# Earlier request for the first weights, stores on another queue, another order at the router, half-size loads at both ends of a weight stream

## The chip, the cores and the metric

One core of a Trainium2 chip. The metric is the time of one execution on the device, in microseconds (us), the median of three runs.

## The reference, cut to what matters

One layer of an encoder on 384 tokens (256 of a prompt, 128 of eight samples), all in float32:

```
z  = rmsnorm(x, g1) @ w_in                      # 1024 x 4420: pool input, q, k, v, indexer, two gates
x += (sig(gate_pool) * (pool(u) @ w_branch_pool)
      + sig(gate_attn) * (sparse_attention(q, k, v, indexer) @ w_branch_attn)) @ w_out
h  = rmsnorm(x, g2)
top 4 of 32 experts by h @ w_router + b_router; gates = softmax of the four
x += sum over the four:  gate * (swiglu(h @ w_gate_up[e] + b_gate_up[e]) @ w_down[e] + b_down[e])
also out: the new k, v, indexer keys, and the last rows of the pool input
```

The experts' weights are 32 x 12.6 MB = 402.7 MB, and all of them are read once.

## The kernel before

The 384 tokens are three tiles of 128. A prologue computes z in nine blocks of columns (`z_tile`), whose weights come through a ring of 1 MB units filled by SyncE's DMA queue; between the blocks TensorE does the work of the indexer and of attention. Then come the branches, `w_out`, and the router: a rank of every token at each of its experts is counted with matmuls against `ustrict` and `ones`, and `pick` (one-hot) gathers up to 64 tokens of each expert into `xT`. The experts are done two at a time, in 16 turns; a turn has 12 loads of weights, 2 MB each, one for each expert in each of six steps: four of gate-up (`j`), two of down. The loads go into nine slots (eight after the first lap), nine are asked for ahead of the first turn, and each further load waits until TensorE has used a slot (`unit_used`). A turn's `combine` adds the rows of the turn before it into x; after the last turn the six tiles of x are stored.

Of the kernel before, what the change touches and what calls it, by code (L numbers as in the profile page):

```python
# [14 lines left out]
P = 128  # L15
# [43 lines left out]
LAST_BANKS = (6, 7, 0, 1, 2, 3)  # L59

# [57 lines left out]
def build(nc, I, O):  # L118
    keep = ExitStack()
    with keep:  # L120
# [152 lines left out]
        gates_ready, wr_scaled = sem("gates_ready"), sem("wr_scaled")  # L273
# [7 lines left out]
        last_in = [sem(f"last_in{q}") for q in range(4)]  # L281
# [22 lines left out]
        def place(k, first):  # L304

            return k if first and k <= DEPTH else (k - 1) % DEPTH

# [25 lines left out]
        def _(sp):  # L333
# [31 lines left out]
            sp.wait_ge(x_in[NT - 1], 16)  # L365
            for k in range(6):
                fill_z(k)
            fill_cache(KC_U, "cache_k")
            fill_z(6)
            fill_cache(VC_U, "cache_v")  # L370
# [10 lines left out]
            def source(k, group, rows=4, row=0):  # L381

                b, j, a = STREAM[k]
                if j < GU_STEPS:
                    return bass.AP(gu_t, group * (4 * D * 2 * FF) + ((2 * b + a) * (D * 2 * FF) + 2 * j * 2 * FF),
                                   [[KC * 2 * FF, P], [1, SCOL]])
                return bass.AP(dn_t, group * (4 * FF * D) + ((2 * b + a) * (FF * D) + (j - GU_STEPS) * (FF // 2) * D + row * D),
                               [[4 * D, P], [1, rows * D]])
# [19 lines left out]
            for k in range(DEPTH + 1, LOADS):  # L408
                sp.wait_ge(unit_used, k - DEPTH if k <= 2 * DEPTH else k - DEPTH + 1)
                load(k, 0, True)  # L410
# [6 lines left out]
            for k in range(LOADS - 2):  # L417
                sp.wait_ge(unit_used, turns * LOADS + (LOADS + k - DEPTH + 1))
                load(k, PAIRS_E // 2 - 1, False)
            sp.wait_ge(unit_used, turns * LOADS + (2 * LOADS - DEPTH))  # L420
            for piece in range(2):
                for a in range(2):
                    k = LOADS - 2 + a
                    sp.dma_start(slot_of(k, False)[:, piece * 2 * D:(piece + 1) * 2 * D],
                                 source(k, PAIRS_E // 2 - 1, 2, 2 * piece)).then_inc(last_in[2 * piece + a], 16)
# [12 lines left out]
        def _(pool):  # L438
# [3 lines left out]
            pool.wait_ge(x_in[NT - 1], 16)  # L442
# [59 lines left out]
        def _(act):  # L502
# [62 lines left out]
            z_evict(0, 0)  # L565
            cache_keys_out(0)
            z_evict(0, 1)
            cache_keys_out(1)
            z_evict(0, 2)
            act.wait_ge(pe_small, 3)  # L570
            A.activation(bvec[:], bank[7][0:H, 0:NREL], ACT.Copy).then_inc(small_out, 1)
            z_evict(1, 0)
# [32 lines left out]
            act.wait_ge(z_out, NT * 4)  # L605
            act.wait_ge(qk_ready, NT)
            act.dma_start(O[2][0, 0].rearrange("(t p) h d -> p t (h d)", p=P), zqk[:, 0:2, 512:]).then_inc(kout, 16)
            act.dma_start(O[6][0].rearrange("b s h d -> (b s) (h d)"), zqk[:, 2, 512:]).then_inc(kout, 16)
            act.dma_start(O[3][0, 0].rearrange("(t p) h d -> p t (h d)", p=P), zv[:, 0:2, :]).then_inc(out_sem_a, 16)
            act.dma_start(O[7][0].rearrange("b s h d -> (b s) (h d)"), zv[:, 2, :]).then_inc(out_sem_a, 16)  # L610
            act.dma_start(O[4][0, 0].rearrange("(t p) d -> p t d", p=P), zi[:, 0:2, 256:320]).then_inc(out_sem_a, 16)
            act.dma_start(O[8][0].rearrange("b s d -> (b s) d"), zi[:, 2, 256:320]).then_inc(out_sem_a, 16)
            act.wait_ge(score_ready, NT)
            act.dma_start(wpool[:], I["w_pool"][0].rearrange("g c d -> c g d")).then_inc(wpool_in, 16)

# [25 lines left out]
            act.wait_ge(z_out, NT * 5)  # L641
            act.dma_start(O[5][0, 0], zu[P - HIST:P, 1, :]).then_inc(kout, 16)
            for b in range(DEC_B):
                act.dma_start(O[9][0, b], zu[DEC_S * b + 1:DEC_S * (b + 1), 2, :]).then_inc(kout, 16)
# [25 lines left out]
            z_evict(5, 1)  # L670
            cache_turned_out(0)
# [48 lines left out]
            for t in range(NT):  # L720
# [4 lines left out]
            act.wait_ge(bgu_turned, 1)  # L725
            A.activation(bguT[:, :, :].rearrange("p e c -> p c e"),
                         bank[5][:, :].rearrange("p (c e) -> p c e", c=16), ACT.Copy).then_inc(bgu_out, 1)
# [14 lines left out]

            for half in range(2):
                gathered_out(0, half)
            act.wait_ge(gt_turned, 1)
            A.activation(back[0:E, :, :], bank[2][0:E, 0:TOK].rearrange("e (t q) -> e t q", t=NT), ACT.Copy).then_inc(back_ready, 1)
# [43 lines left out]
        def _(dve):  # L790
# [228 lines left out]
            lg, ex, sel, eq, pre = (rt[:, m, :] for m in range(5))  # L1019
            dve.wait_ge(h2_ready, NT)  # L1020
# [27 lines left out]
            dve.wait_ge(sel_ready, 1)  # L1048
            dve.wait_ge(rank_done, 1)
# [28 lines left out]
            step(V.tensor_reduce(need, bank[0][:, 128:128 + E], AX.X, ALU.max))  # L1078
# [66 lines left out]
        def _(pe):  # L1145
# [38 lines left out]
            z_tile(0, 0)  # L1184
            pe.wait_ge(idx_in, 16)
            cache_keys(0)
            z_tile(0, 1)
            cache_keys(1)
            z_tile(0, 2)
# [3 lines left out]
            z_tile(1, 0)  # L1193
# [267 lines left out]
            def route(t):  # L1461

                pe.wait_ge(x1t_a, t + 1)
                pe.wait_ge(x1t_v, t + 1)
                for c in range(KC):
                    last = T.matmul(bank[4][:, t * E:(t + 1) * E], x1T[t][:, c, :], wr[:, c, :],  # L1466
                                    start=(c == 0), stop=(c == KC - 1))
                last.then_inc(route_done, 1)
# [11 lines left out]
            route(0)  # L1480
# [5 lines left out]
            pe.wait_ge(x1_ready, 4)  # L1486
            turn_x1(1)
            out_tile(5)
            route(1)
            turn_x1(2)  # L1490
            route(2)

# [3 lines left out]
            for t in range(NT):  # L1496
                for s in range(t):
                    T.matmul(bank[0][:, t * E:(t + 1) * E], ones, sel[:, s * E:(s + 1) * E], start=(s == 0), stop=False)
                last = T.matmul(bank[0][:, t * E:(t + 1) * E], ustrict, sel[:, t * E:(t + 1) * E], start=(t == 0), stop=True)
            last.then_inc(rank_done, 1)  # L1500
# [12 lines left out]
            for t in range(NT):  # L1513
                last = T.matmul(bank[0][:, 128:128 + E], ones, sel[:, t * E:(t + 1) * E], start=(t == 0), stop=(t == NT - 1))
            last.then_inc(count_done, 1)
            pe.wait_ge(gates_ready, 1)
            for t in range(NT):
                last = T.transpose(bank[2][0:E, t * P:(t + 1) * P], gate[:, t, :], ident)
            last.then_inc(gt_turned, 1)

            def turn(it, lap, b, first, final):
# [5 lines left out]
                def unit_ready(k):  # L1527

                    q = place(k, first)
                    pe.wait_ge(slot_in[q], 16 if first and k <= DEPTH else (it * 3 + (3 * lap + (k - 1) // DEPTH + 1)) * 16)  # L1530

                def combine():

                    pe.wait_ge(xt_ready, nth(2, 2))
                    pe.wait_ge(rows_ready, nth(2, 2))
                    for q in range(6):
                        t, h = divmod(q, 2)
                        if q >= 4:
                            pe.wait_ge(y_added, nth(6, q - 3))
                        T.matmul(bank[4 + (q + 2) % 4][:, :], back[:, t, :], y[:, 512 * h:512 * h + 512],  # L1540
                                 start=True, stop=True).then_inc(y_part, 1)
# [8 lines left out]
                pe.wait_ge(back_ready, nth(1, 1))  # L1550
                if first and b == 0:
                    pe.wait_ge(bgu_out, 1)
                    pe.wait_ge(route_ready, 1)
                for j in range(GU_STEPS):
# [3 lines left out]
                    for a in range(2):  # L1558
                        unit_ready(k + a)
                    for r in range(2):  # L1560
                        w = 2 * j + r
                        for n in range(4) if w < KC - 1 else (0, 2, 1, 3):
                            for a in range(2):
                                last = T.matmul(bank[n][64 * a:64 * a + 64, :], xT[:, w, 64 * a:64 * a + 64],  # L1564
                                                slot_of(k + a, first)[:, 2 * FF * r + 512 * n:2 * FF * r + 512 * n + 512],
                                                start=(w == 0), stop=(w == KC - 1))
                            if w == KC - 1:
                                last.then_inc(gu_done, 1)
                                if n == 1:
                                    pe.wait_ge(gu_copied_a, nth(3, 1))  # L1570
                                    turn_back(0)
                    if j < GU_STEPS - 1:
                        last.then_inc(unit_used, 2)
                    if j == 0:
                        combine()
# [15 lines left out]
                for h in range(2):  # L1591
# [6 lines left out]
                    for c in range(4):  # L1598
                        if split and c % 2 == 0:
                            for a in range(2):  # L1600
                                pe.wait_ge(last_in[c + a], 16)
# [62 lines left out]
```

## Time and profile before

| | |
|---|---|
| time, median of three runs | 1299.76 us (1299.4 to 1304.86) |
| profiled execution: time, span | 1297.61 us, 1295.8 us |
| TensorE matmul busy | 1240.2 us (96%) |
| VectorE, ScalarE, GpSimd busy | 329.3, 175.4, 35.3 us |
| HBM read | 439.24 MB |
| GB/s in slices 9 to 14 of 40 (0 is the first, 32.4 us each) | 357, 184, 183, 424, 395, 429 |
| GB/s in slices 14 to 38, in 39 | 427 to 429, 238 |

The span is cut in 40 equal slices; the first turn of the experts begins in slice 11. The end of a matmul is modelled, so a busy TensorE is not one at its peak, and it can be busy while the loads set the pace. In the chain of waits below, a line `PE bank L1564` is a stretch of gate-up matmuls, L1604 of down matmuls, L1174 of z, L1506 of the gather; `DMA` is the time from a transfer's issue to its landing, and `ACTq` the issue of a DMA by ScalarE's queue.

### The profile page before, as it was taken

How to read it: one execution, taken by the hardware profiler on the slowest of the kernel's cores; microseconds unless marked ns; L12 is line 12 of the kernel's file. 1: busy time of each engine (PE TensorE's matmuls, PEld its weight loads, DVE VectorE, ACT ScalarE, POOL GpSimd, SP SyncE). 2: the span in 40 equal slices, each digit the busy share in tenths (PEclk: the TensorE clock that was granted, in tenths of full speed). 3: DMA queues.
4: the chain of work that ended last, by engine and by line, in shares of the span. 5: the costliest groups of instructions: out<-in, count | busy, mean ns of one | idle time of the engine just before them, and what ended most of it. 6: DMA issues, size and time to landing. Idle time of an engine off the chain costs nothing.

```text
span 1295.8 us, 14239 instructions
## 1 busy us (share of the span) xinstructions
PE 1240.2 (96%) x5815; PEld 565.4 (44%) x5815; DVE 329.3 (25%) x592; ACT 175.4 (14%) x352; POOL 35.3 (3%) x39
## 2 busy tenths in 40 slices
PE   6998999999899999999999999999999999999998
PEld 3454556444554344443434434343434344343433
DVE  0185404021322123221212322121212222121213
ACT  2121424001201010010101001010101011010101
POOL 3102020000000000000000000000000000000000
PEclk9999999999899999999999999999999999999999
DMA  8324233328449999999999999999999999999995
GB/s 296 110 100 145 84 107 130 137 87 357 184 183 424 395 429 428 428 427 428 428 428 428 427 428 428 429 429 428 429 429 428 428 429 429 428 428 428 427 428 238
DMA packets 46417, 443.28 MB, mean 342 GB/s; under 512 B 5012, under 2 KB 6828, under 8 KB 21007
## 3 DMA queue, kind: packets, MB, share of 16 engines
q1 hardware_dynamic: 42080, 434.93, 80.5%
q10 hardware_dynamic: 3006, 4.87, 1.1%
q0 software_dynamic: 1296, 2.99, 0.7%
q8 instruction: 25, 0.41, 0.1%
q14 instruction: 10, 0.07, 0.0%
HBM read 439.24 MB, written 3.53 MB: 342 GB/s over the span
## 4 chain that ended last, share of the span: by engine, by line
PE 74%; DMA 23%; issue 1%; DVE 1%; ACTq 0%; SPq 0%; ACT 0%; PEldq 0%; DVEq 0%
PE bank L1564 19%; PE bank L1604 17%; PE bank L1174 14%; DMA ring<-in_w_gate_up 11%; DMA near<-in_w_gate_up 11%; PE bank L1506 7%; PE bank L1449 3%; PE bank L1402 3%; PE bank L1547 3%; PE bank L1540 2%; DMA ring<-in_w_in 1%; PE bank L1613 1%; DMA x<-in_x_sample 0%; PE bank L1466 0%; PE bank L1626 0%
## 5 line engine op out<-in xcount | busy, mean ns | idle before, releaser
L1564 PE MATMUL bank<-near,xT 128*64 128x512 f32 x1280 | 448.2, 598 | 23.3 <-DMA near<-in_w_gate_up 9.7
L1564 PE MATMUL bank<-ring,xT 128*64 128x512 f32 x768 | 335.3, 599 | 7.5 <-PE bank L1604 5.8
L1564 PEld LDWEIGHTS bank<-near,xT 128*64 128x64 f32 x1280 | 138.0, 137 | 234.2 <-issue 230.9
L1604 PE MATMUL bank<-near,aT 128*64 128x512 f32 x656 | 226.6, 595 | 1.8 <-DVE aT L1123 1.8
L1174 PE MATMUL bank<-ring,hT 128*128 128x512 f32 (+1 forms) x432 | 185.7, 586 | 5.5 <-DMA ring<-in_w_in 5.5
L1604 PE MATMUL bank<-ring,aT 128*64 128x512 f32 x368 | 162.8, 595 | 0.0
L1065 DVE TENSOR_TENSOR x<-x,bank 128x512 f32<-128x512 f32 x102 | 70.1, 688 | 363.8 <-PE bank L1540 362.5
L1564 PEld LDWEIGHTS bank<-ring,xT 128*64 128x64 f32 x768 | 100.8, 138 | 86.6 <-issue 84.4
L1174 PEld LDWEIGHTS bank<-ring,hT 128*128 128x128 f32 x432 | 81.7, 193 | 98.2 <-issue 94.0
L1604 PEld LDWEIGHTS bank<-near,aT 128*64 128x64 f32 x656 | 68.4, 137 | 105.6 <-issue 102.6
L758 ACT ACTIVATE gu<-bank 128x512 f32<-128x512 f32 x48 | 28.7, 597 | 549.0 <-PE bank L1564 549.0
L1506 PE MATMUL bank<-pick,h 128*128 128x128 f32 x768 | 93.7, 280 | 1.0 <-DVE pick L1055 1.0
L1506 PEld LDWEIGHTS bank<-pick,h 128*128 128x128 f32 x768 | 91.2, 197 | 1.2 <-DVE pick L1055 1.2
L1540 PE MATMUL bank<-y,back 128*128 128x512 f32 x192 | 86.7, 601 | 0.0
L1106 DVE COPY gu<-bank 128x512 f32<-128x512 f32 x16 | 11.1, 692 | 297.0 <-PE bank L1564 297.0
L1604 PEld LDWEIGHTS bank<-ring,aT 128*64 128x64 f32 x368 | 48.5, 137 | 28.8 <-issue 28.0
L1540 PEld LDWEIGHTS bank<-y,back 128*128 128x128 f32 x192 | 35.2, 190 | 51.2 <-issue 51.2
L1547 PEld LDWEIGHTS bank<-cst,gu 128*128 128x128 f32 x256 | 34.3, 208 | 26.0 <-issue 26.0
L1449 PE MATMUL bank<-ring,mixT 128*128 128x512 f32 x96 | 43.6, 612 | 0.0
L1547 PE MATMUL bank<-cst,gu 128*128 128x128 f32 x256 | 41.6, 296 | 0.0
L769 ACT ACTIVATE y<-bank 128x512 f32<-128x512 f32 x31 | 18.5, 597 | 94.8 <-PE bank L1604 94.8
L1449 PEld LDWEIGHTS bank<-ring,mixT 128*128 128x128 f32 x96 | 18.6, 196 | 22.6 <-issue 22.6
(254 smaller groups left out, 658.5 us busy)
## 6 DMA issues: line engine op xcount, KB each, us to landing
near<-in_w_gate_up SPq DMA_DIRECT2D x80, 2048.0 KB, 24.0
ring<-in_w_gate_up SPq DMA_DIRECT2D x48, 2048.0 KB, 25.0
near<-in_w_down SPq DMA_DIRECT2D x40, 2048.0 KB, 23.3
ring<-in_w_down SPq DMA_DIRECT2D x22, 2048.0 KB, 26.0
ring<-in_w_in SPq DMA_DIRECT2D x16, 1024.0 KB, 7.5
ring<-in_w_out SPq DMA_DIRECT2D x4, 1024.0 KB, 6.8
ring<-in_cache_k SPq DMA_DIRECT2D x2, 1024.0 KB, 8.7
ring<-in_cache_v SPq DMA_DIRECT2D x2, 1024.0 KB, 7.3
```

The source lines that it names most:

```text
L758: A.activation(gu[:, 512 * q:512 * q + 512], bank[q][:, :], ACT.Copy).then_inc(gu_copied_a, 1)
L769: A.activation(y[:, 512 * q:512 * q + 512], bank[4 + q][:, :], ACT.Copy).then_inc(rows_ready, 1)
L1065: V.tensor_tensor(x[:, t, 512 * h:512 * h + 512], x[:, t, 512 * h:512 * h + 512], bank[b][:, :], ALU.add).then_inc(done, 1)
L1174: last = T.matmul(z_bank(k, t)[:, 0:w], hT[:, c, t * P:(t + 1) * P], ring[:, (u + c // 4) % RING, (c % 4) * w:(c % 4 + 1) * w], start=(c = ...
L1402: last = T.matmul(bank[b][:, :], src[:, c, t * P:(t + 1) * P], ring[:, (u0 + c // 2) % RING, o:o + 512], start=(c == 0), stop=(c == 3))
L1449: last = T.matmul(bank[WO_BANKS[m]][:, :], mixT[:, c, t * P:(t + 1) * P], ring[:, (WO_U + c // 2) % RING, o:o + 512], start=(c == 0), stop ...
L1506: last = T.matmul(bank[6 + half][:, c * P:(c + 1) * P], h2[:, t, (4 * half + c) * P:(4 * half + c + 1) * P], pick[:, t, :, :].rearrange("p ...
L1540: T.matmul(bank[4 + (q + 2) % 4][:, :], back[:, t, :], y[:, 512 * h:512 * h + 512], start=True, stop=True).then_inc(y_part, 1)
L1547: last = T.transpose(bank[q][:, c * P:(c + 1) * P], gu[:, c0:c0 + 509:4], ident)
L1564: last = T.matmul(bank[n][64 * a:64 * a + 64, :], xT[:, w, 64 * a:64 * a + 64], slot_of(k + a, first)[:, 2 * FF * r + 512 * n:2 * FF * r + ...
L1604: last = T.matmul(bank[4 + n][64 * a:64 * a + 64, :], aT[:, 4 * h + c, 64 * a:64 * a + 64], slot_of(k + a, first)[:, D * c + 512 * n:D * c ...
L1613: last = T.transpose(bank[2][:, t * P:(t + 1) * P], pickg[:, t, :, :].rearrange("p a s -> p (a s)"), ident)
```

## The change

The first fills of `w_in` wait for the first tile of x instead of the third, and GpSimd's small loads wait for the second unit of `w_in`; the three tiles of block 0 of z run one after the other. Stores of k, v, indexer keys and pool rows move from ScalarE's queue to SyncE's, and the load of `w_pool` comes later on ScalarE's. At the router the transposes of the gate-up biases go behind the last router matmul, and the second tile's router matmuls are cut in two around the transposes of the third. The ranks are counted in two matmuls over all three tiles, with the sums of earlier tiles made by VectorE, in place of six. The counts, the turned gates and the waits for `route_ready` go from ahead of the first turn to behind its first step, and `combine` from behind step 0 to behind step 1 of every turn. The first two refills come in halves, the first halves when one of the two rows of step 0 is used. In the last turn loads 18, 19, 22 and 23 come in halves; before, 22 and 23 did.

```diff
 LAST_BANKS = (6, 7, 0, 1, 2, 3)
+LAST_SPLIT = (18, 19, 22, 23)
...
-        last_in = [sem(f"last_in{q}") for q in range(4)]
+        last_in = [sem(f"last_in{q}") for q in range(8)]
+        row_used = sem("row_used")
...
+        def last_of(k, part):
+            return 4 * (k // 20) + 2 * part + k % 2
         def slot_of(k, first):
...
-            sp.wait_ge(x_in[NT - 1], 16)
+            sp.wait_ge(x_in[0], 16)
             for k in range(6):
                 fill_z(k)
+            sp.wait_ge(z_out, NT * 4)
+            sp.wait_ge(qk_ready, NT)
+            sp.dma_start(O[2][0, 0].rearrange("(t p) h d -> p t (h d)", p=P), zqk[:, 0:2, 512:]).then_inc(kout, 16)
+            sp.dma_start(O[6][0].rearrange("b s h d -> (b s) (h d)"), zqk[:, 2, 512:]).then_inc(kout, 16)
+            sp.dma_start(O[4][0, 0].rearrange("(t p) d -> p t d", p=P), zi[:, 0:2, 256:320]).then_inc(out_sem_a, 16)
+            sp.dma_start(O[8][0].rearrange("b s d -> (b s) d"), zi[:, 2, 256:320]).then_inc(out_sem_a, 16)
+            sp.dma_start(O[3][0, 0].rearrange("(t p) h d -> p t (h d)", p=P), zv[:, 0:2, :]).then_inc(out_sem_a, 16)
+            sp.dma_start(O[7][0].rearrange("b s h d -> (b s) (h d)"), zv[:, 2, :]).then_inc(out_sem_a, 16)
             fill_cache(KC_U, "cache_k")
             fill_z(6)
+            sp.wait_ge(z_out, NT * 5)
+            sp.dma_start(O[5][0, 0], zu[P - HIST:P, 1, :]).then_inc(kout, 16)
+            for b in range(DEC_B):
+                sp.dma_start(O[9][0, b], zu[DEC_S * b + 1:DEC_S * (b + 1), 2, :]).then_inc(kout, 16)
             fill_cache(VC_U, "cache_v")
...
-            def source(k, group, rows=4, row=0):
+            def source(k, group, part=0, size=SCOL):
...
                 if j < GU_STEPS:
-                    return bass.AP(gu_t, group * (4 * D * 2 * FF) + ((2 * b + a) * (D * 2 * FF) + 2 * j * 2 * FF),
-                                   [[KC * 2 * FF, P], [1, SCOL]])
-                return bass.AP(dn_t, group * (4 * FF * D) + ((2 * b + a) * (FF * D) + (j - GU_STEPS) * (FF // 2) * D + row * D),
-                               [[4 * D, P], [1, rows * D]])
+                    return bass.AP(gu_t, group * (4 * D * 2 * FF) + ((2 * b + a) * (D * 2 * FF) + 2 * j * 2 * FF + part * size),
+                                   [[KC * 2 * FF, P], [1, size]])
+                return bass.AP(dn_t, group * (4 * FF * D) + ((2 * b + a) * (FF * D) + (j - GU_STEPS) * (FF // 2) * D + part * size),
+                               [[4 * D, P], [1, size]])
+            def load_part(k, group, first, part, arrival):
+                size = SCOL // 2
+                sp.dma_start(slot_of(k, first)[:, part * size:(part + 1) * size], source(k, group, part, size)).then_inc(arrival, 16)
...
                 load(k, 0, True)
-            for k in range(DEPTH + 1, LOADS):
+            for part in range(2):
+                if part == 0:
+                    sp.wait_ge(row_used, 1)
+                else:
+                    sp.wait_ge(unit_used, 2)
+                for k in (DEPTH + 1, DEPTH + 2):
+                    load_part(k, 0, True, part, slot_in[place(k, True)])
+            for k in range(DEPTH + 3, LOADS):
                 sp.wait_ge(unit_used, k - DEPTH if k <= 2 * DEPTH else k - DEPTH + 1)
...
                     load(k, (i + 1) % (PAIRS_E // 2), False)
-            for k in range(LOADS - 2):
+            for k in range(LOADS):
+                if k in LAST_SPLIT and k % 2 == 0:
+                    continue
                 sp.wait_ge(unit_used, turns * LOADS + (LOADS + k - DEPTH + 1))
-                load(k, PAIRS_E // 2 - 1, False)
-            sp.wait_ge(unit_used, turns * LOADS + (2 * LOADS - DEPTH))
-            for piece in range(2):
-                for a in range(2):
-                    k = LOADS - 2 + a
-                    sp.dma_start(slot_of(k, False)[:, piece * 2 * D:(piece + 1) * 2 * D],
-                                 source(k, PAIRS_E // 2 - 1, 2, 2 * piece)).then_inc(last_in[2 * piece + a], 16)
+                if k not in LAST_SPLIT:
+                    load(k, PAIRS_E // 2 - 1, False)
+                else:
+                    for part in range(2):
+                        for a in range(2):
+                            load_part(k - 1 + a, PAIRS_E // 2 - 1, False, part, last_in[last_of(k - 1 + a, part)])
...
-            pool.wait_ge(x_in[NT - 1], 16)
+            pool.wait_ge(unit_in[1], 16)
             pool.dma_start(ikc[:], I["cache_idx_k"][0].rearrange("b s d -> s b d")).then_inc(idx_in, 16)
...
-            z_evict(0, 0)
+            for t in range(NT):
+                z_evict(0, t)
             cache_keys_out(0)
-            z_evict(0, 1)
             cache_keys_out(1)
-            z_evict(0, 2)
+            z_evict(1, 0)
             act.wait_ge(pe_small, 3)
             A.activation(bvec[:], bank[7][0:H, 0:NREL], ACT.Copy).then_inc(small_out, 1)
-            z_evict(1, 0)
...
-            act.wait_ge(z_out, NT * 4)
-            act.wait_ge(qk_ready, NT)
-            act.dma_start(O[2][0, 0].rearrange("(t p) h d -> p t (h d)", p=P), zqk[:, 0:2, 512:]).then_inc(kout, 16)
-            act.dma_start(O[6][0].rearrange("b s h d -> (b s) (h d)"), zqk[:, 2, 512:]).then_inc(kout, 16)
-            act.dma_start(O[3][0, 0].rearrange("(t p) h d -> p t (h d)", p=P), zv[:, 0:2, :]).then_inc(out_sem_a, 16)
-            act.dma_start(O[7][0].rearrange("b s h d -> (b s) (h d)"), zv[:, 2, :]).then_inc(out_sem_a, 16)
-            act.dma_start(O[4][0, 0].rearrange("(t p) d -> p t d", p=P), zi[:, 0:2, 256:320]).then_inc(out_sem_a, 16)
-            act.dma_start(O[8][0].rearrange("b s d -> (b s) d"), zi[:, 2, 256:320]).then_inc(out_sem_a, 16)
-            act.wait_ge(score_ready, NT)
-            act.dma_start(wpool[:], I["w_pool"][0].rearrange("g c d -> c g d")).then_inc(wpool_in, 16)
             for m in range(0, 8, 2):
...
-            act.wait_ge(z_out, NT * 5)
-            act.dma_start(O[5][0, 0], zu[P - HIST:P, 1, :]).then_inc(kout, 16)
-            for b in range(DEC_B):
-                act.dma_start(O[9][0, b], zu[DEC_S * b + 1:DEC_S * (b + 1), 2, :]).then_inc(kout, 16)
...
             z_evict(5, 1)
+            act.dma_start(wpool[:], I["w_pool"][0].rearrange("g c d -> c g d")).then_inc(wpool_in, 16)
             cache_turned_out(0)
...
             second_sum(1)
-            act.wait_ge(bgu_turned, 1)
-            A.activation(bguT[:, :, :].rearrange("p e c -> p c e"),
-                         bank[5][:, :].rearrange("p (c e) -> p c e", c=16), ACT.Copy).then_inc(bgu_out, 1)
             x1_out(1)
...
+            act.wait_ge(bgu_turned, 1)
+            A.activation(bguT[:, :, :].rearrange("p e c -> p c e"),
+                         bank[5][:, :].rearrange("p (c e) -> p c e", c=16), ACT.Copy).then_inc(bgu_out, 1)
             for half in range(2):
...
             act.wait_ge(gt_turned, 1)
-            A.activation(back[0:E, :, :], bank[2][0:E, 0:TOK].rearrange("e (t q) -> e t q", t=NT), ACT.Copy).then_inc(back_ready, 1)
+            A.activation(back[0:E, :, :], bank[4][0:E, 0:TOK].rearrange("e (t q) -> e t q", t=NT), ACT.Copy).then_inc(back_ready, 1)
             act.wait_ge(bdn_in, 16)
...
+            V.memset(rt[:, 5, 0:E], 0.0)
...
             dve.wait_ge(sel_ready, 1)
+            V.tensor_copy(rt[:, 5, E:2 * E], sel[:, 0:E])
+            V.tensor_tensor(rt[:, 5, 2 * E:3 * E], sel[:, 0:E], sel[:, E:2 * E], ALU.add).then_inc(prior_ready, 1)
             dve.wait_ge(rank_done, 1)
...
-            step(V.tensor_reduce(need, bank[0][:, 128:128 + E], AX.X, ALU.max))
+            step(V.tensor_reduce(need, bank[5][:, 0:E], AX.X, ALU.max))
...
-            z_tile(0, 0)
+            for t in range(NT):
+                z_tile(0, t)
             pe.wait_ge(idx_in, 16)
             cache_keys(0)
-            z_tile(0, 1)
             cache_keys(1)
-            z_tile(0, 2)
+            z_tile(1, 0)
             pe.wait_ge(relb_in, 32)
...
             T.matmul(bank[7][0:H, 0:NREL], relb[:], onehot[:], start=True, stop=True).then_inc(pe_small, 1)
-            z_tile(1, 0)
...
-            def route(t):
+            def route(t, c0, c1):
...
                 pe.wait_ge(x1t_v, t + 1)
-                for c in range(KC):
+                for c in range(c0, c1):
                     last = T.matmul(bank[4][:, t * E:(t + 1) * E], x1T[t][:, c, :], wr[:, c, :],
                                     start=(c == 0), stop=(c == KC - 1))
-                last.then_inc(route_done, 1)
+                if c1 == KC:
+                    last.then_inc(route_done, 1)
...
             pe.wait_ge(wr_scaled, 1)
-            route(0)
+            route(0, 0, KC)
+            turn_x1(1)
+            out_tile(5)
+            route(1, 0, 4)
+            turn_x1(2)
+            route(1, 4, KC)
+            route(2, 0, KC)
             pe.wait_ge(bgu_in, 16)
...
             last.then_inc(bgu_turned, 1)
-            pe.wait_ge(x1_ready, 4)
-            turn_x1(1)
-            out_tile(5)
-            route(1)
-            turn_x1(2)
-            route(2)
             pe.wait_ge(sel_ready, 1)
...
             ones = bc(small, 95, [(0, P)])
-            for t in range(NT):
-                for s in range(t):
-                    T.matmul(bank[0][:, t * E:(t + 1) * E], ones, sel[:, s * E:(s + 1) * E], start=(s == 0), stop=False)
-                last = T.matmul(bank[0][:, t * E:(t + 1) * E], ustrict, sel[:, t * E:(t + 1) * E], start=(t == 0), stop=True)
-            last.then_inc(rank_done, 1)
+            T.matmul(bank[0][:, 0:NT * E], ustrict, sel, start=True, stop=False)
+            pe.wait_ge(prior_ready, 1)
+            T.matmul(bank[0][:, 0:NT * E], ones, rt[:, 5, :], start=False, stop=True).then_inc(rank_done, 1)
...
             gather(1)
-            for t in range(NT):
-                last = T.matmul(bank[0][:, 128:128 + E], ones, sel[:, t * E:(t + 1) * E], start=(t == 0), stop=(t == NT - 1))
-            last.then_inc(count_done, 1)
-            pe.wait_ge(gates_ready, 1)
-            for t in range(NT):
-                last = T.transpose(bank[2][0:E, t * P:(t + 1) * P], gate[:, t, :], ident)
-            last.then_inc(gt_turned, 1)
+            def gates_and_counts():
+                for t in range(NT):
+                    last = T.matmul(bank[5][:, 0:E], ones, sel[:, t * E:(t + 1) * E], start=(t == 0), stop=(t == NT - 1))
+                last.then_inc(count_done, 1)
+                pe.wait_ge(gates_ready, 1)
+                for t in range(NT):
+                    last = T.transpose(bank[4][0:E, t * P:(t + 1) * P], gate[:, t, :], ident)
+                last.then_inc(gt_turned, 1)
...
                     q = place(k, first)
-                    pe.wait_ge(slot_in[q], 16 if first and k <= DEPTH else (it * 3 + (3 * lap + (k - 1) // DEPTH + 1)) * 16)
+                    extra = 1 if q < 2 else 0
+                    pe.wait_ge(slot_in[q], 16 if first and k <= DEPTH else (it * 3 + (3 * lap + (k - 1) // DEPTH + 1 + extra)) * 16)
...
-                    pe.wait_ge(xt_ready, nth(2, 2))
                     pe.wait_ge(rows_ready, nth(2, 2))
+                    if opening:
+                        pe.wait_ge(route_ready, 1)
+                        pe.wait_ge(back_ready, 1)
                     for q in range(6):
...
-                pe.wait_ge(back_ready, nth(1, 1))
-                if first and b == 0:
-                    pe.wait_ge(bgu_out, 1)
-                    pe.wait_ge(route_ready, 1)
+                opening = first and b == 0
+                if not opening:
+                    pe.wait_ge(back_ready, nth(1, 1))
                 for j in range(GU_STEPS):
...
                     k = 12 * b + 2 * j
-                    for a in range(2):
-                        unit_ready(k + a)
+                    split = final and k in LAST_SPLIT
+                    if not split:
+                        for a in range(2):
+                            unit_ready(k + a)
                     for r in range(2):
+                        if split:
+                            for a in range(2):
+                                pe.wait_ge(last_in[last_of(k + a, r)], 16)
                         w = 2 * j + r
+                        if w == 4:
+                            pe.wait_ge(xt_ready, nth(2, 2))
                         for n in range(4) if w < KC - 1 else (0, 2, 1, 3):
...
                                     turn_back(0)
+                        if opening and w == 0:
+                            last.then_inc(row_used, 1)
                     if j < GU_STEPS - 1:
                         last.then_inc(unit_used, 2)
-                    if j == 0:
+                    if opening and j == 0:
+                        pe.wait_ge(bgu_out, 1)
+                        gates_and_counts()
+                    if j == 1:
+                        pe.wait_ge(xt_ready, nth(2, 2))
                         combine()
...
                             for a in range(2):
-                                pe.wait_ge(last_in[c + a], 16)
+                                pe.wait_ge(last_in[last_of(k + a, c // 2)], 16)
                         for n in range(2):
...
```

## Rows read from the trace of the kernel before

**Rows 1.** The chain of waits, whole span: start us, us, what.

```profile
8.78 12.72 DMA ring<-in_w_in
...
331.90 2.03 PE bank L1484 x16
...
356.53 8.36 PE bank L1506 x48
367.03 7.09 PE bank L1564 x32
...
1232.12 29.05 DMA near<-in_w_gate_up
```

**Rows 2.** The chain of waits from 112 to 126 us, the same columns.

```profile
117.81 0.41 ACTq L607
...
121.42 0.58 ACTq L614
```

**Rows 3.** The timeline of the ranks: start us, us, engine, instruction, [idle before <-releaser].

```profile
355.63 0.26 DVE L1051 SCALAR_TENSOR_TENSOR rank<-bank,rt 128x96 f32<-128x96 f32 x1 [2.94 <-PE bank L1499]
```

More of the change, by code:

```diff
@@ L272, in build @@
         bgu_turned, bgu_out = sem("bgu_turned"), sem("bgu_out")
-        gates_ready, wr_scaled = sem("gates_ready"), sem("wr_scaled")
+        gates_ready, wr_scaled, prior_ready = sem("gates_ready"), sem("wr_scaled"), sem("prior_ready")
         flipped, flip_out = sem("flipped"), sem("flip_out")
```

## The prediction

> From the first turn of the experts on, the DMA stream sets the pace: slices 14 to 38 move 427 to 429 GB/s, and in the last turn TensorE still waits for gate-up weights that were 29.05 us under way [rows 1]. So whatever lets the refills of that stream start earlier moves the end by as much, and TensorE's own savings count only ahead of the first turn and behind the last landing.
>
> Ahead of it nearly everything is a chain of TensorE. At the start the second unit of w_in took 12.72 us to land [rows 1], because the small loads of GpSimd share the engines; asked for some 3 us earlier and without them, it should land near 12, and hT becomes the limit. I count 4 us. The stores on ScalarE's queue lie on the chain from 117.81 to 122.00 us [rows 2]; moved away, 4 us more. At the router, the bias transposes (2.03 us ahead of the sixth output tile [rows 1]) move into a wait, with some gain from the reordered last transposes: 2.5 us, perhaps 4 if the slow clock behind them goes too. VectorE waited 2.94 us for the ranks [rows 3]; two matmuls should take half: 1.5 us. The gather ends at 364.89 and gate-up starts at 367.03 [rows 1]: 2 us go.
>
> The refills began when step 0 was done, 7.09 us into the turn [rows 1]; now half of the first two is asked for 3.5 us into it, and step 1 ends before combine, so the stream is about 4.5 us further on. In the last turn step 3 can run half its matmuls before the last half lands: 2 to 3 us, as far as down's weights are there in time.
>
> Sum: 4 + 4 + 2.5 + 1.5 + 2 + 4.5 + 2.5 = 21 us.
>
> It ends on the other side, not faster, if the changed order of releases spoils the stream: at 415 GB/s instead of 428, its 890 us would grow by some 27 us, and the time would be near 1305 us.
>
> I predict 1278.5 us, range 1271 to 1288; chances: faster by over 0.5% 0.94, within 0.5% 0.04, slower 0.02.

## The result and the profile after

The changed kernel takes 1281.39 us, median of four runs (1277.36 to 1283.16), against 1299.58 us for the kernel before (1297.33 to 1304.86): a ratio of 0.985, with a 95% interval of 0.9812 to 0.9888, or 18.2 us less. The profiled execution took 1280.96 us, its span is 1279.2 us.

The chain of waits of the changed kernel, whole span (start us, us, what), with the lines that answer to [rows 1]; L1193 is a z tile, L1522 the gather, L1592 gate-up, L1562 combine, L1638 down:

```profile
5.43 7.03 DMA ring<-in_w_in
12.60 23.82 PE bank L1193 x48
...
326.14 6.87 PE bank L1467 x16
...
343.26 7.05 PE bank L1522 x48
350.32 7.02 PE bank L1592 x32
...
1194.48 30.82 DMA ring<-in_w_gate_up
1225.44 7.09 PE bank L1592 x32
1232.53 5.35 PE bank L1562 x12
1237.87 13.03 PE bank L1592 x60
```

The first unit of w_in is asked for at 5.43 us and lands at 12.46; the first three z tiles start then and run without a gap, where before the first tile waited until 21.50 us for its second unit. GpSimd, which now waits for that second unit, goes on at 15.45 us. The gather begins at 343.26 us instead of 356.53, and gate-up follows it at once. At the other end TensorE's last wait for a load is at step 1 of the last turn (until 1225.30 us), not at step 3; from there it runs through to the end.

The stretch with the stores [rows 2], chain of waits of the changed kernel from 100 to 126 us, same columns:

```profile
114.79 0.70 ACT zv L571
115.48 0.14 issue
115.62 2.81 PE bank L1287 x24
118.43 6.87 PE bank L1193 x16
```

The six stores and the load of `w_pool` that stood between the eviction of zv and the transposes are gone.

The ranks [rows 3], timeline of the changed kernel (start us, us, engine, instruction, [idle before <-releaser]):

```profile
341.16 0.74 PE L1514 MATMUL bank<-rt,cst 128*128 128x96 f32 x2 [1.34 <-DVE rt L1064]
...
341.69 0.63 PE L1516 MATMUL bank<-rt,small 128*128 128x96 f32 x2
342.36 0.26 DVE L1070 SCALAR_TENSOR_TENSOR rank<-bank,rt 128x96 f32<-128x96 f32 x1 [0.95 <-PE bank L1516]
...
350.25 7.09 PE L1592 MATMUL bank<-near,xT 128*64 128x512 f32 x32
...
353.94 4.24 SPq L411 DMA_DIRECT2D near<-in_w_down  x4
```

The last line is the issue of the first halved refills, 3.7 us after the first gate-up matmul. The kernel before issued its first refill 7.1 us after its own (same columns):

```profile
374.15 0.81 SPq L392 DMA_DIRECT2D near<-in_w_down  x2
```

So the refills began 20.2 us earlier, but the end of the span came 16.6 us earlier, as the first gate-up matmul did (367.03 to 350.25, 16.8 us). From that matmul to the end it is 1295.8 - 367.03 = 928.8 us before and 1279.2 - 350.25 = 929.0 us after.

Where the lead of 3.4 us went is seen in the stretches behind the first gate-up matmul. Kernel before (stretch in us; its length, then busy us and instructions of each engine, granted TensorE clock, DMA share, GB/s):

```profile
367.03:384.00 16.97, 16.97 (x66) 6.45 (x68) 5.32 (x9) 0.80 (x2) 0.00 (x0) 1.00 0.53 205
384.00:401.00 17.00, 17.00 (x81) 5.67 (x77) 1.58 (x3) 1.19 (x2) 0.00 (x0) 1.00 0.90 368
401.00:423.00 22.00, 21.58 (x131) 11.63 (x130) 6.26 (x11) 4.42 (x8) 0.00 (x0) 1.00 0.98 415
423.00:440.00 17.00, 17.00 (x66) 6.42 (x68) 5.32 (x9) 0.29 (x2) 0.00 (x0) 1.00 0.97 404
440.00:457.00 17.00, 17.00 (x81) 5.72 (x77) 1.64 (x3) 1.20 (x2) 0.00 (x0) 1.00 0.99 403
457.00:480.00 23.00, 21.50 (x127) 11.52 (x127) 6.20 (x11) 4.83 (x9) 0.00 (x0) 1.00 1.00 426
480.00:536.00 56.00, 55.52 (x271) 23.35 (x271) 13.16 (x22) 5.53 (x10) 0.00 (x0) 1.00 1.01 429
```

The changed kernel, the same stretches after its own first gate-up matmul:

```profile
350.25:367.20 16.95, 16.95 (x78) 6.17 (x78) 1.63 (x7) 2.56 (x4) 0.00 (x0) 1.00 0.71 262
367.20:384.20 17.00, 17.00 (x72) 5.99 (x71) 5.45 (x10) 0.91 (x2) 0.00 (x0) 1.00 0.88 358
384.20:406.20 22.00, 22.00 (x132) 11.92 (x133) 7.15 (x12) 3.71 (x7) 0.00 (x0) 1.00 0.92 381
406.20:423.20 17.00, 16.55 (x73) 6.30 (x70) 0.67 (x1) 1.28 (x3) 0.00 (x0) 1.00 0.90 370
423.20:440.20 17.00, 17.00 (x72) 6.00 (x71) 5.33 (x10) 0.94 (x2) 0.00 (x0) 1.00 1.01 427
440.20:463.20 23.00, 22.80 (x134) 11.90 (x132) 7.15 (x12) 4.43 (x9) 0.00 (x0) 1.00 1.00 406
463.20:519.20 56.00, 54.57 (x269) 23.38 (x271) 13.16 (x22) 5.27 (x10) 0.00 (x0) 1.00 1.01 429
```

In the first 17 us the changed kernel moves 57 GB/s more, which is 1.0 MB; in the next three stretches its DMA stands idle more often. SyncE's queue waits there for TensorE to use a slot, up to 13.1 us at a time, so the likely reason is that every slot freed so far is full again. Length times rate, summed over the first six lines (113 us), gives 42.4 MB before and 41.8 MB after. From there on both run at 427 to 430 GB/s with nearly the same work left; over the whole span both read 439.24 MB.

### The profile page after: what moved, and what is told of

Its sections match the earlier page's. It is cut to its first block, busy times and chain, and to the rows that moved or that the text cites. A ratio compares the mean times of both kernels' runs of the same rounds, so it can differ in the third digit from the quotient of the medians.

```text
span 1279.2 us, 14235 instructions
## 1 busy us (share of the span) xinstructions
PE 1233.9 (96%) x5807; PEld 563.1 (44%) x5807; DVE 329.3 (26%) x595; ACT 175.9 (14%) x352; POOL 35.3 (3%) x39
## 3 DMA queue, kind: packets, MB, share of 16 engines
HBM read 439.24 MB, written 3.53 MB: 346 GB/s over the span
## 4 chain that ended last, share of the span: by engine, by line
PE 71%; DMA 24%; issue 3%; PEld 1%; DVE 1%; SPq 0%; ACT 0%; PEldq 0%; ACTq 0%; DVEq 0%
DMA ring<-in_w_gate_up 23%; PE bank L1592 22%; PE bank L1193 14%; PE bank L1638 12%; PE bank L1522 5%; PE bank L1562 5%; PE bank L1467 3%; PE bank L1420 3%; PE bank L1569 2%; PEld bank L1592 1%; DMA ring<-in_w_in 1%; PE bank L1660 0%; PE bank L1647 0%; SPq L415 0%; PE bank L1313 0%
## 5 line engine op out<-in xcount | busy, mean ns | idle before, releaser
L1592 PE MATMUL bank<-near,xT 128*64 128x512 f32 x1280 | 449.2, 598 | 20.0 <-DMA ring<-in_w_gate_up 12.8
L1592 PE MATMUL bank<-ring,xT 128*64 128x512 f32 x768 | 336.5, 601 | 7.4 <-PE bank L1638 5.8
L1592 PEld LDWEIGHTS bank<-near,xT 128*64 128x64 f32 x1280 | 136.4, 137 | 228.1 <-issue 218.2
L1638 PE MATMUL bank<-near,aT 128*64 128x512 f32 x656 | 226.6, 596 | 1.8 <-DVE aT L1142 1.8
L1193 PE MATMUL bank<-ring,hT 128*128 128x512 f32 (+1 forms) x432 | 184.6, 585 | 2.9 <-DMA ring<-in_w_in 2.9
L1638 PE MATMUL bank<-ring,aT 128*64 128x512 f32 x368 | 162.9, 596 | 0.0
L1592 PEld LDWEIGHTS bank<-ring,xT 128*64 128x64 f32 x768 | 100.0, 138 | 88.0 <-issue 87.8
L1193 PEld LDWEIGHTS bank<-ring,hT 128*128 128x128 f32 x432 | 82.0, 193 | 94.7 <-issue 90.5
L1638 PEld LDWEIGHTS bank<-near,aT 128*64 128x64 f32 x656 | 68.5, 137 | 105.5 <-issue 102.6
L1522 PE MATMUL bank<-pick,h 128*128 128x128 f32 x768 | 92.4, 278 | 0.9 <-DVE pick L1074 0.9
L1522 PEld LDWEIGHTS bank<-pick,h 128*128 128x128 f32 x768 | 89.9, 195 | 1.2 <-DVE pick L1074 1.2
L1562 PE MATMUL bank<-y,back 128*128 128x512 f32 x192 | 86.7, 601 | 0.0
L1638 PEld LDWEIGHTS bank<-ring,aT 128*64 128x64 f32 x368 | 48.6, 137 | 28.8 <-issue 28.0
L1562 PEld LDWEIGHTS bank<-y,back 128*128 128x128 f32 x192 | 35.2, 190 | 51.2 <-issue 51.2
L1129 DVE TENSOR_TENSOR tg<-bank,bguT 128x512 f32<-128x512 f32 x32 | 22.1, 691 | 21.6 <-PE bank L1569 21.6
```

The lines of the kernel that those rows point to most:

```text
L1129: chain(V.tensor_tensor(g.rearrange("p c (a s) -> p c a s", a=2), bank[h][:, :].rearrange("p (c a s) -> p c a s", c=4, a=2), bc(bguT, pair ...
L1193: last = T.matmul(z_bank(k, t)[:, 0:w], hT[:, c, t * P:(t + 1) * P], ring[:, (u + c // 4) % RING, (c % 4) * w:(c % 4 + 1) * w], start=(c = ...
L1522: last = T.matmul(bank[6 + half][:, c * P:(c + 1) * P], h2[:, t, (4 * half + c) * P:(4 * half + c + 1) * P], pick[:, t, :, :].rearrange("p ...
L1638: last = T.matmul(bank[4 + n][64 * a:64 * a + 64, :], aT[:, 4 * h + c, 64 * a:64 * a + 64], slot_of(k + a, first)[:, D * c + 512 * n:D * c ...
```

## The experiments

Theory A says that the gain is TensorE's chain ahead of the first gate-up matmul, and that the changes to the expert stream (loads cut in halves, earlier refills, later combine) add nothing. Rival P is the prediction's split, 7 us of the gain from the stream. Rival B is that the halves gain 7 us and the later combine loses as much. The times of the kernel before beside these runs have a median of 1300.11 us (1295.89 to 1303.16, 13 runs).

**The chain ahead of the first turn alone** (the changed kernel without the changes to the stream):

```diff
-LAST_SPLIT = (18, 19, 22, 23)
+LAST_SPLIT = (22, 23)
...
-            for part in range(2):
...
-            for k in range(DEPTH + 3, LOADS):
+            for k in range(DEPTH + 1, LOADS):
...
-                    if j == 1:
+                    if j == 0:
                         pe.wait_ge(xt_ready, nth(2, 2))
                         combine()
```

> The changed kernel with its changes to the expert stream undone: the first refills whole and asked for after step 0, loads 18 and 19 of the last turn whole, combine behind step 0 in every turn. What stays is the shorter chain ahead of the first turn. Theory A (in both traces the span ends 929 us after the first gate-up matmul: 1295.8 - 367.03 = 928.8 before, 1279.2 - 350.25 = 929.0 after, so the stream's changes are worth nothing): first gate-up within 0.5 us of 350.3, time 1280 to 1284 us (combine waits about 1 us for the gates in the first turn), against 1281.4 with all changes. Rival P, the prediction's own split (the stream's changes are worth 7 us, the chain only the rest): about 1288 us. Rival B (the halves gain 7 us and the later combine loses 7): as A here.

Measured: 1282.91 us (1280.32 to 1284.35), ratio 0.9859 (0.9834 to 0.9883). Its chain of waits:

```profile
347.42 7.02 PE bank L1585 x32
363.91 19.89 PE bank L1585 x92
...
1217.67 27.52 DMA near<-in_w_gate_up
...
1256.70 7.09 PE bank L1631 x32
```

Nearly all of the gain (17.2 us) is there without any change to the stream; P's 1288 us lies outside the runs. The first gate-up matmul came 3 us earlier than in the trace of the changed kernel, which the expectation did not foresee, and the end 932.4 us after it; 1.3 us of that is combine's wait for VectorE's `turns_i` in the first turn.

**The changes to the stream alone**, in the kernel before:

```diff
+LAST_SPLIT = (18, 19, 22, 23)
...
+            for part in range(2):
+                if part == 0:
+                    sp.wait_ge(row_used, 1)
+                else:
+                    sp.wait_ge(unit_used, 2)
+                for k in (DEPTH + 1, DEPTH + 2):
+                    load_part(k, 0, True, part, slot_in[place(k, True)])
...
-                    if j == 0:
+                    if j == 1:
+                        pe.wait_ge(xt_ready, nth(2, 2))
                         combine()
```

> The kernel before with only the changes to the expert stream: the first two refills in halves, the first halves asked for after one row; loads 18 and 19 of the last turn in halves too; combine behind step 1 in every turn. Everything ahead of the first turn stays as before. Theory A: the refills start 3.5 us earlier against the first gate-up matmul, but the 42 MB of the first 113 us land no earlier, and the end still comes 929 us after that matmul: 1297 to 1302 us, no difference from 1299.6. Rival P: 7 us less, about 1292.5 us. Rival B: as A here.

Measured: 1298.4 us (1295.76 to 1300.23, ten runs), ratio 0.9983 (0.9969 to 0.9998). So the stream's changes are worth 2 us, at most 4, and P's 1292.5 us is out. Its chain of waits from 1210 us on, where the last wait is at step 1 as in the changed kernel:

```profile
1212.95 30.86 DMA ring<-in_w_gate_up
...
1243.94 7.09 PE bank L1590 x32
1251.03 5.35 PE bank L1559 x12
1256.38 13.03 PE bank L1590 x60
```

Steps 2 and 3 of the last turn (the 60 matmuls in 13.03 us) run without a wait, so the halves of loads 18 and 19 have nothing to shorten.

**combine back behind step 0, halves kept:**

```diff
-                    if j == 1:
+                    if j == 0:
                         pe.wait_ge(xt_ready, nth(2, 2))
                         combine()
```

> The changed kernel with combine put back behind step 0 in every turn; the halves of the first refills and of the last loads stay. Theory A: the stream's rate and the first gate-up matmul set the end, 1279 to 1284 us; TensorE's last wait for a load moves back from step 1 of the last turn towards step 3. Rival B (the halves gain 7 us, the later combine loses as much): about 1274 us. Rival P makes no difference of it: the halves of the last loads can work again, 1281 or a little less.

Measured: 1282.14 us (1280.75 to 1284.71), ratio 0.9849 (0.9829 to 0.9869). B's 1274 us is out. The chain of waits from 1210 us on:

```profile
1217.93 7.10 PE bank L1592 x32
...
1225.49 31.25 DMA ring<-in_w_down
1256.74 0.14 issue
1256.88 10.02 PE bank L1638 x32
```

Now TensorE's last wait is for the down weights, 3.3 us inside the 10.02 us of the first down step: with halves at step 3 the wait is not saved, it moves to the next loads of the same queue.

**No halves, combine behind step 1:**

```diff
-LAST_SPLIT = (18, 19, 22, 23)
+LAST_SPLIT = (22, 23)
...
-            for part in range(2):
...
-            for k in range(DEPTH + 3, LOADS):
+            for k in range(DEPTH + 1, LOADS):
```

> The changed kernel with the first refills whole and asked for after step 0, and loads 18 and 19 of the last turn whole; combine stays behind step 1. Theory A: the first refill is issued 3.5 us later against the first gate-up matmul and nothing follows from it, 1279 to 1284 us. Rival P: about 1287 us, the halves of the refills and of the last loads lost. Rival B: about 1288 us, the gain of the halves gone and the loss from combine left.

Measured: 1278.9 us (1277.89 to 1279.4), ratio 0.9825 (0.9806 to 0.9844): no slower than with the halves. P and B, at 1287 and 1288 us, are out. But this is also 4.0 us less than the chain alone took (1280.32 to 1284.35), and the two kernels differ only in where combine stands. So theory A is not right in all: the later combine adds something.

All six traces by their landmarks (the z tiles are the second of block 1 and the one behind the transposes of q and k; the MB are summed from six stretches as above):

| kernel | start of z tile 1, us | z tile 2, us | first gate-up, us | MB in the next 113 us | first gate-up to end, us |
|---|---|---|---|---|---|
| before | 50.52 | 123.46 | 367.03 | 42.4 | 928.8 |
| stream changes alone | 53.76 | 127.13 | 370.38 | 42.6 | 927.3 |
| all changes | 48.22 | 118.43 | 350.25 | 41.8 | 929.0 |
| no halves | 45.89 | 116.10 | 348.52 | 42.1 | 929.1 |
| combine back | 47.41 | 117.63 | 350.67 | 41.3 | 932.2 |
| chain alone | 44.92 | 115.14 | 347.35 | 40.6 | 932.4 |

The last column moves by 5 us, the one of the first gate-up matmul by 23. Among the four kernels with the shorter chain the last column follows combine alone: 932.2 and 932.4 us with it behind step 0, 929.0 and 929.1 us behind step 1, each time with the halves and without them.

## Why the prediction was right in its sum, and wrong in its split

It forecast 1278.5 us (1271 to 1288), 21 us less; 1281.4 us was measured, 18.2 us less. The main cause is that TensorE reaches the first gate-up matmul 16.8 us earlier (367.03 us before, 350.25 us after), and the 16 turns behind it take 929 us either way. With the shorter chain kept and every change to the expert stream (the loads of the experts' weights) undone, the kernel took 1282.9 us, 17.2 us less than the 1300.1 us of the kernel before beside it; with the stream's changes alone in the kernel before, it took 1298.4 us.

- **The step that failed: "whatever lets the refills of that stream start earlier moves the end by as much"** (7 us expected: 4.5 from the refills, which come in halves and so are asked for earlier, and from the later combine; 2.5 from halves of the last loads). It took the DMA stream to set the pace from the first turn on. The first refill was issued 7.1 us after the first gate-up matmul before, and 3.7 us after it in the changed kernel, and that was worth nothing: without the halves the changed kernel took 1278.9 us, with them 1281.4 us, and from the first gate-up matmul to the end it is 929.1 and 929.0 us. The loads go into slots that TensorE frees at its own pace. In the first two turns the changed kernel's stream moves only 358 to 381 GB/s in three of the stretches, where it can do 429, and its queue waits for TensorE to use a slot; the page before had shown the same with 395 GB/s in slice 13. So the weights landed 113 us after the first gate-up matmul are 42.4 MB before and 41.8 MB after. From there the stream is full and the remaining work nearly the same. What counts, as these rates suggest, is the moment at which the stream last runs out of free slots, and that moment hangs on TensorE's start, not on the first refill.
- **The last loads.** Half loads for step 3 of the last turn were to save 2 to 3 us. But combine, moved behind step 1, gives the queue 5.35 us more before steps 2 and 3, so TensorE waits for the last time at step 1 (until 1225.30 us) and runs through step 3. With combine put back behind step 0 the halves are in use, and TensorE waits 3.3 us for the down weights behind them instead: 1282.1 us.
- **The later combine is the only one of the stream's changes that shows.** With the shorter chain, the time from the first gate-up matmul to the end is 932.2 and 932.4 us with combine behind step 0, and 929.0 and 929.1 us behind step 1, each with the halves and without. Some 1.3 us of these 3.2 are the wait for `turns_i` in the first turn, which combine behind step 0 meets since the counts were moved there. In time it is 1282.9 against 1278.9 us without the halves, and 1282.1 against 1281.4 us with them. So the halves could be left out.
- **The start (second unit of `w_in` asked for earlier and without small loads beside it): 4 us forecast, about 5.5 found.** Asked for 2.9 us earlier and without GpSimd's small loads, the second unit is there by 15.45 us (when GpSimd goes on) instead of 21.50 us, so the first z tile no longer stops in its middle. The forecast had `hT` as the next limit; it is the first unit, which lands at 12.46 us, when `hT` has been done since 11.4 us. Up to the second tile of block 1 of z the two traces of before and after differ by 2.3 us only; but that landmark scatters by 3 us among kernels with the same prologue (50.5 and 53.8 us in the two with the old one; 44.9, 45.9, 47.4 and 48.2 us in the four with the new one), and the means are 52.1 and 46.6 us. Part of the scatter is there from the first loads on: with the old prologue the last tile of x landed at 8.26 and 9.33 us. With the new one most of it lies in the first three z tiles, which take 21.3 to 23.8 us. The matmul of the relative bias, now behind the first tile of block 1, gave 0.6 us back: TensorE waits there for ScalarE's eviction of `bvec`.
- **The stores of k, v and the rest, moved off ScalarE's queue: 4 us forecast, 4.4 found.** From that second tile to the z tile behind the transposes of q and k it is 72.9 and 73.4 us with the stores on ScalarE's queue and 70.2 us in all four kernels without them. This z tile itself takes 6.87 us instead of 8.56 and 8.26 us: in the stretch that holds it the mean granted clock was 0.82 and 0.81 with the stores and 1.00 without.
- **Router, ranks, gather: 6 us forecast, about 9.5 found.** From that z tile to the first gate-up matmul it is 243.4 us by the mean of two traces and 232.4 us by that of four, of which 1.5 us are the z tile's own. The mechanisms were right and the sizes low. The ranks took 1.25 us from the last addition to `sel` instead of 2.94 us (1.5 us forecast, 1.7 found); the 2.1 us between gather and gate-up went to nothing; the bias transposes (2.03 us) left the chain. What was given only as a perhaps came in full: the sixth output tile takes 6.87 us instead of 8.56 us. The third tile's transposes, done between the two halves of the second tile's router matmuls, brought 1.0 us more. The gather took 7.05 us instead of 8.36 us, but 8.27 us in the changed kernel with combine put back, so its share is not sure.

So 14 us forecast for the chain were about 19 us by the mean of the traces, and 7 us forecast for the stream were 0 to 2. The two errors cancelled, and that the sum came out so near is luck. The rest of the scatter of the start stays unexplained, and no run takes apart what the start's, the stores' and the router's changes each do to the time: their sizes are read from traces.

The rate left no room. The long stretches move 427 to 430 GB/s. The Trainium skill ("DMA: Bandwidth & Descriptors", section "Where 436 GB/s comes from") gives 435 GB/s as the ceiling of the fabric into SBUF; the trace agrees, as the stream runs at 98% of it.

## What to carry to other kernels

When a stream goes through a ring of slots, ask when it last ran out of free slots, and what sets that moment; the time at which it begins is only worth something if the slots are still free later. A shorter chain ahead of the consumer's first step moves everything behind it; here 16.8 us at the first gate-up matmul were 16.6 us at the end. And a wait that is cut up at one step is worth looking for at the next: see first at which step the consumer waits in the new order.

## What the runs showed of the hardware

TensorE's granted clock fell around the router, and cost time there, also where the engine had not been idle. These are stretches of the kernel before (columns as in the stretches above):

```profile
335.00:344.00 9.00, 9.00 (x23) 4.07 (x22) 1.06 (x2) 0.44 (x2) 0.00 (x0) 0.81 0.00 0
...
349.50:352.70 3.20, 0.00 (x0) 0.00 (x0) 2.95 (x17) 0.74 (x3) 0.00 (x0) 0.50 1.08 461
352.70:356.50 3.80, 2.77 (x12) 2.63 (x12) 0.81 (x2) 0.00 (x0) 0.00 (x0) 0.50 1.01 431
```

and of the changed kernel:

```profile
326.00:333.00 7.00, 7.00 (x21) 3.18 (x19) 0.91 (x2) 0.33 (x1) 0.00 (x0) 1.00 0.00 0
```

The first line is the sixth output tile: it began at half clock (0.50, that is 1.2 of 2.4 GHz, from 335 to 338 us; 0.81 is the mean of the whole stretch) although TensorE had not been idle. It had run 5 us of small matmuls just before (the router's with 32 columns, the bias transposes with 32, eight transposes of 128). With the bias transposes gone from there the tile has the full clock and takes 6.87 us. In the next two lines TensorE waits for VectorE's choice of experts, and then does the ranks, at 0.50; but the clock had begun to fall before that wait, in the last router matmuls (0.73 from 348.0 to 349.4 us). The Trainium skill ("TensorE: Matmul & The Clock Gate", section "Part 1: The HAM clock gate") says that the clock gate has two states, 1.2 and 2.4 GHz, set by how busy the engine has been recently; both traces agree on the two states, 0.50 and 1.00. What the traces add is that the clock also fell behind an unbroken row of small matmuls: the sixth output tile took 8.56 and 8.33 us in the two kernels that had the bias transposes ahead of it, and 6.87 us in all four that had not.
